# Four RMS norms of a mixer, attention and MoE trunk: 1/rms applied behind the product, transposes tile by tile

**Profile.** How to read it: one execution, slowest core, us unless ns; L and a number is a source line. 1 busy time by engine, 2 the same in 40 slices (tenths; PEclk the granted TensorE clock), 3 DMA queues, 4 the chain that set the end, 5 groups by cost and what they waited for, 6 DMA issues and landing times.

```text
span 1630.2 us, 21289 instructions
## 1 busy us (share of the span) xinstructions
PE 1534.0 (94%) x8017; PEld 1317.4 (81%) x8017; DVE 1258.2 (77%) x1012; ACT 1009.1 (62%) x862; POOL 66.8 (4%) x88
## 2 busy tenths in 40 slices
PE   6897889999899787999999999999999999999993
PEld 6896869999798676888888888888888888888883
DVE  5987555444659646788888888988888888888886
ACT  5344444343454444677777777777777777777774
POOL 3200003200010001000000000000000000000000
PEclk9998999999999898999999999999999999999997
DMA  9643439955443324899999999999999999999993
GB/s 349 215 155 117 155 103 297 353 180 201 157 156 104 116 80 172 287 384 374 388 384 352 396 384 363 397 376 363 395 382 363 394 380 366 394 383 357 395 383 131
DMA packets 211360, 476.06 MB, mean 292 GB/s; under 512 B 8081, under 2 KB 32834, under 8 KB 211312
## 3 DMA queue, kind: packets, MB, share of 16 engines
q1 hardware_dynamic: 203568, 448.82, 76.1%
q0 software_dynamic: 6304, 21.26, 3.9%
q10 hardware_dynamic: 1440, 5.31, 0.8%
HBM read 454.92 MB, written 20.45 MB: 292 GB/s over the span
## 4 chain that ended last, share of the span: by engine, by line
issue 60%; PE 32%; DVE 5%; ACT 1%; DMA 1%; POOL 0%; POOLq 0%; SPq 0%; DVEq 0%; ACTq 0%
PE bank L1316 6%; PE bank L1317 6%; PE bank L1318 6%; DVE z L962 1%; PE bank L1328 1%; PE bank L1330 1%; PE bank L1329 1%; DVE w_lo L353 1%; PE bank L1513 1%; PE bank L1512 1%; PE bank L1297 1%; PE bank L1514 1%; PE bank L1411 1%; PE bank L1476 1%; PE bank L1490 1%
## 5 line engine op out<-in xcount | busy, mean ns | idle before, releaser
L353 DVE TENSOR_TENSOR w_lo<-raw,w_hi 128x2048 fp32r<-128x2048 f32 (+1 forms) x422 | 960.6, 2287 | 273.9 <-ACT w_hi L348 273.8
L348 ACT ACTIVATE w_hi<-raw 128x2048 fp32r<-128x2048 f32 (+1 forms) x422 | 807.1, 1914 | 302.3 <-PE bank L1585 105.1
L1583 PE MATMUL bank<-w_hi,xe_hi 128*128 128x512 f32 x896 | 355.0, 396 | 1.2 <-DVE w_lo L353 0.9
L1585 PE MATMUL bank<-w_hi,xe_lo 128*128 128x512 f32 x896 | 350.0, 391 | 0.0
L1584 PE MATMUL bank<-w_lo,xe_hi 128*128 128x512 f32 x896 | 349.6, 390 | 0.0
L1316 PE MATMUL bank<-act_hi,w_hi 128*128 128x256 f32 x816 | 235.9, 289 | 7.9 <-issue 4.2
L1317 PE MATMUL bank<-act_lo,w_hi 128*128 128x256 f32 x816 | 234.2, 287 | 0.0
L1318 PE MATMUL bank<-act_hi,w_lo 128*128 128x256 f32 x816 | 234.1, 287 | 0.0
L1583 PEld LDWEIGHTS bank<-w_hi,xe_hi 128*128 128x128 f32 x896 | 168.6, 188 | 37.5 <-DVE w_lo L353 4.1
L1585 PEld LDWEIGHTS bank<-w_hi,xe_lo 128*128 128x128 f32 x896 | 168.6, 188 | 36.1
L1584 PEld LDWEIGHTS bank<-w_lo,xe_hi 128*128 128x128 f32 x896 | 168.7, 188 | 33.7
(11 more groups left out here) (248 smaller groups left out, 1247.4 us busy)
## 6 DMA issues: line engine op xcount, KB each, us to landing
raw<-in_w_gu_moe_dram SPq DMA_DIRECT2D x227, 1024.0 KB, 7.5
raw<-in_w_down_moe_dram SPq DMA_DIRECT2D x112, 1024.0 KB, 7.2
raw<-in_w_gu_dense_dram SPq DMA_DIRECT2D x22, 1024.0 KB, 5.2
raw<-in_w_in_dram SPq DMA_DIRECT2D x16, 1024.0 KB, 8.6
raw<-in_w_down_dense_dram SPq DMA_DIRECT2D x11, 1024.0 KB, 4.9
x_sorted<-stat POOLq DMA_DIRECT2D x17, 512.0 KB, 12.5
raw<-in_w_mem_kv_dram SPq DMA_DIRECT2D x8, 1024.0 KB, 6.8
raw<-in_w_out_dram SPq DMA_DIRECT2D x8, 1024.0 KB, 4.9
```

The costliest lines, as they stand in the source:

```text
L348: nc.scalar.activation(w_hi[q % SPLIT][:, 0:n], raw[q % RAW][:, 0:n], ACT.Copy).then_inc(hi_done, 1)
L353: nc.vector.tensor_tensor(w_lo[q % SPLIT][:, 0:n], raw[q % RAW][:, 0:n], w_hi[q % SPLIT][:, 0:n].bitcast(F32), ALU.subtract).then_inc(lo_d ...
L1583: mm(dst, xe_hi[:, kk, :], hi[:, k, :], start=kk == 0, stop=False)
L1585: ins = mm(dst, xe_lo[:, kk, :], hi[:, k, :], start=False, stop=kk == KD - 1)
```

**Old kernel.**

| what | before |
|---|---|
| median time of three runs | 1630.31 us |
| the profiled execution: its time, its span | 1631.95 us, 1630.2 us |
| TensorE (PE) busy | 1534.0 us, 94% of the span |
| VectorE (DVE) busy | 1258.2 us, 77% |
| ScalarE (ACT) busy | 1009.1 us, 62% |
| one `w_lo` of 128x2048 on VectorE (L353) | 2287 ns, x422 |
| one `w_hi` of 128x2048 on ScalarE (L348) | 1914 ns, x422 |
| mean granted clock of TensorE | 0.975 of full speed |

**Task.**

```python
def rms_norm(x, g):
    y = x * lax.rsqrt(jnp.mean(x * x, axis=-1, keepdims=True) + EPS)
    return y * g

for l in range(DEPTH):
    x = x + mixer_block(rms_norm(x, mix_norm_g[l]), ...)
    x = x + memory_cross_attention(rms_norm(x, xattn_norm_g[l]), mem_k, mem_v, w_q[l], w_o[l])
    h = rms_norm(x, ffn_norm_g[l])
    if l % 2 == 0:
        x = x + swiglu(h, w_gu_dense[l // 2], w_down_dense[l // 2])   # silu(h @ gate) * (h @ up) @ down
    else:
        x = x + moe_swiglu(h, w_router[l // 2], w_gu_moe[l // 2], w_down_moe[l // 2])
return rms_norm(x, final_norm_g)
```

**Modification.** Norms 2, 3, 5 and 6 (`LEAN`) no longer put rstd into `xn`: VectorE multiplies each half tile of the residual by the gain alone as soon as it has been added, and TensorE transposes it. All squares of these norms are ScalarE's. rstd is applied behind the product: in the attention as the scale of the softmax's Exp and of its maximum; in the dense FFN, where tokens lie along the free axis, by a tile that holds rstd along that axis on all partitions (a diagonal and one matmul with ones), by which VectorE multiplies gate and up; for the router by the scale of the margin's Exp, and the tokens themselves are scaled by ScalarE in place before they are split. TensorE's order changes: the transposes of the second half stand between the first and the second pair of blocks of wq; those ahead of the feed-forward parts stand inside wo and between the first matmuls of gate and up, or of the router; the first chunk of gate and up takes its pieces by halves in turn. The router's weights are split before norm 6, and the three weight pieces around norm 6 are split at other places of the streams.

```diff
...
+            def tile_squares(n, n0, c):
+
+                cols = slice(c * 512, (c + 1) * 512)
+                for t in range(NT):
+                    if t == 0:
+                        act.wait_ge(res_added, 2 * (n - 2) + c + 1)
+                    else:
+                        act.wait_ge(pair_free[(n0 + c) % 2], (n0 + c) // 2 + 1)
+                    if c:
+                        act.wait_ge(squared, SQUARED[n] + t + 1)
+                    nc.scalar.activation(squares[t], res[:, t, cols], ACT.Square,
+                                         accum_out=part[:, t, c:c + 1]).then_inc(squared, 1)
...
-                norm(norm_i)
-                norm_split(norm_i)
+                for c in range(2):
+                    tile_squares(norm_i, n0 + 2, c)
+                    norm_split(norm_i, (c,))
+                root(norm_i)
...
-                                                   scale=1.0 / 16, bias=top_neg[:, i:i + 1],
+                                                   scale=rstd16[:, t:t + 1], bias=top_neg[:, i:i + 1],
...
-                hi_upto(q0 + N_SQ - 1 + AHEAD)
+                hi_upto(q0 + N_SQ - 2 + AHEAD)
                 norm_i += 1
-                norm(norm_i)
-                norm_split(norm_i)
+                if layer:
+                    act.wait_ge(s_wr, 16)
+                    nc.scalar.activation(wr_hi[:, :, :], wr[:, :, :], ACT.Copy).then_inc(wr_split, 1)
+                preload(ACT.Sqrt)
+                for c in range(2):
+                    tile_squares(norm_i, n0, c)
+                    norm_split(norm_i, (c,))
+                    hi_upto(q0 + N_SQ - 1 + AHEAD)
+                root(norm_i)
                 if layer == 0:
 
                     q0, n0 = BASE[0]["ffn"]
                     preload(ACT.Silu)
+                    act.wait_ge(r_sum, 1)
+                    nc.scalar.activation(rstd_all, bank[4][:, 0:S], ACT.Copy).then_inc(r_all, 1)
                     for j in range(NF):
                         g = q0 + ffn_piece("gate", j)
                         hi_upto(g + AHEAD)
-                        act.wait_ge(used, g + 1)
-                        if j >= 2:
-                            act.wait_ge(f_prod, j - 1)
-                        nc.scalar.activation(f_sil[j % 2][:, :], pair[j % 2][0][:, :], ACT.Silu).then_inc(f_silu, 1)
+                        act.wait_ge(f_gate, j + 1)
+                        nc.scalar.activation(f_sil[j % 2][:, :], f_sil[j % 2][:, :], ACT.Silu).then_inc(f_silu, 1)
...
-            act.wait_ge(s_wr, 16)
-            nc.scalar.activation(wr_hi[:, :, :], wr[:, :, :], ACT.Copy).then_inc(wr_split, 1)
+            act.wait_ge(norm_r, len(LEAN))
+            for t in range(NT):
+                nc.scalar.activation(xn[:, t, :], xn[:, t, :], ACT.Copy, scale=rstd[:, t:t + 1]).then_inc(tok_scaled, 1)
+            act.wait_ge(tok_scaled, NT)
+            nc.scalar.activation(tok_hi[:, :, :], xn[:, :, :], ACT.Copy).then_inc(tok_split, 1)
             hi_upto(MOE0 + AHEAD_E - 1)
-            nc.scalar.activation(tok_hi[:, :, :], xn[:, :, :], ACT.Copy).then_inc(tok_split, 1)
             preload(ACT.Exp)
             act.wait_ge(margins, 1)
-            nc.scalar.activation(ex[:, :, :], diff[:, :, :], ACT.Exp).then_inc(r_exp, 1)
+            for t in range(NT):
+                ins = nc.scalar.activation(ex[:, t, :], diff[:, t, :], ACT.Exp, scale=rstd[:, t:t + 1])
+            ins.then_inc(r_exp, 1)
...
+            def gained(n, c, t):
+
+                cols = slice(c * 512, (c + 1) * 512)
+                nc.vector.tensor_tensor(xn[:, t, cols], res[:, t, cols], gain[:, cols], ALU.mult).then_inc(norm_x, 1)
+
+            def lean_norm(n, n0, add, second_tile, between):
+
+                i = LEAN.index(n)
+                for c in range(2):
+                    m = n0 + c
+                    dve.wait_ge(tile_out, 2 * i + c + 1)
+                    add(c, 0).then_inc(res_added, 1)
+                    if c == 1 and between is None:
+                        norm_split(n, (0,))
+                    second_tile(c)
+                    add(c, 1).then_inc(pair_free[m % 2], 1)
+                    if c == 0:
+                        dve.wait_ge(s_gain, 16 * n)
+                    dve.wait_ge(res_added, 2 * (n - 2) + c + 1)
+                    gained(n, c, 0)
+                    dve.wait_ge(pair_free[m % 2], m // 2 + 1)
+                    gained(n, c, 1)
+                    if c == 0 and between is not None:
+                        norm_split(n, (0,))
+                        between()
+                dve.wait_ge(squared, SQUARED[n] + 4)
+                nc.vector.tensor_tensor(ss, part[:, :, 0], part[:, :, 1], ALU.add).then_inc(norm_ss, 1)
+                norm_split(n, (1,))
+                dve.wait_ge(norm_sd, n + 1)
+                nc.vector.reciprocal(rstd, sd).then_inc(norm_r, 1)
+                dve.wait_ge(norm_r, i + 1)
...
+                lean_norm(norm_i, n0 + 2, add_conf, conf_second_tile, None)
+                link(nc.vector.tensor_scalar(rstd16, rstd, 1.0 / 16, None, ALU.mult))
                 lo_upto(BASE[layer]["wq"][0] + N_SQ - 1 + AHEAD)
                 for h in range(HEADS):
                     dve.wait_ge(scores, layer * HEADS + h + 1)
                     link(nc.vector.tensor_reduce(top_sum[:, 2 * h:2 * h + 2],
                                                  bank[4 + h][:, :].rearrange("p (t s) -> p t s", t=NT), AX.X, ALU.max))
-                    nc.vector.tensor_scalar(top_neg[:, 2 * h:2 * h + 2], top_sum[:, 2 * h:2 * h + 2], -1.0 / 16, None,
-                                            ALU.mult).then_inc(top, 1)
+                    nc.vector.scalar_tensor_tensor(out=top_neg[:, 2 * h:2 * h + 2], in0=top_sum[:, 2 * h:2 * h + 2],
+                                                   scalar=-1.0 / 16, in1=rstd, op0=ALU.mult,
+                                                   op1=ALU.mult).then_inc(top, 1)
...
-                add_chunks(*BASE[layer]["wo"])
+                q0, n0 = BASE[layer]["wo"]
+                lo_upto(q0 + N_SQ - 3 + AHEAD)
                 norm_i += 1
-                norm(norm_i)
-                norm_split(norm_i)
+                if layer:
+                    dve.wait_ge(wr_split, 1)
+                    nc.vector.tensor_tensor(wr_lo[:, :, :], wr[:, :, :], wr_hi[:, :, :].bitcast(F32),
+                                            ALU.subtract).then_inc(wr_split, 1)
+
+                def add_attn(c, t):
+                    cols = slice(c * 512, (c + 1) * 512)
+                    return nc.vector.tensor_tensor(res[:, t, cols], pair[(n0 + c) % 2][t][:, :], res[:, t, cols], ALU.add)
+
+                def attn_second_tile(c):
+                    if c == 0:
+                        dve.wait_ge(used, q0 + 2)
+                    else:
+                        lo_upto(q0 + N_SQ - 1 + AHEAD)
+                        dve.wait_ge(used, q0 + N_SQ)
+
+                lean_norm(norm_i, n0, add_attn, attn_second_tile, lambda: lo_upto(q0 + N_SQ - 2 + AHEAD))
                 if layer == 0:
+                    for t in range(NT):
+                        ins = nc.vector.tensor_scalar(rstd_diag[:, t * P:(t + 1) * P], ident, rstd[:, t:t + 1], None, ALU.mult)
+                    ins.then_inc(r_diag, 1)
                     q0, n0 = BASE[0]["ffn"]
+                    on_both = rstd_all.rearrange("p (b s) -> p b s", b=1).broadcast_to([P, 2, S])
+
+                    def blocks(t):
+                        return t[:, :].rearrange("p (b s) -> p b s", b=2)
+
                     for j in range(NF):
+                        lo_upto(q0 + ffn_piece("gate", j) + AHEAD)
+                        dve.wait_ge(used, q0 + ffn_piece("gate", j) + 1)
+                        if j == 0:
+                            dve.wait_ge(r_all, 1)
+                        gate, up = (blocks(t) for t in pair[(j + 1) % 2])
+                        nc.vector.tensor_tensor(blocks(f_sil[j % 2]), gate, on_both, ALU.mult).then_inc(f_gate, 1)
                         lo_upto(q0 + ffn_piece("up", j) + AHEAD)
                         dve.wait_ge(used, q0 + ffn_piece("up", j) + 1)
-                        dve.wait_ge(f_silu, j + 1)
                         if j >= 2:
                             dve.wait_ge(f_ahi, j - 1)
-                        ins = nc.vector.tensor_tensor(f_a[j % 2][:, :], pair[j % 2][1][:, :], f_sil[j % 2][:, :], ALU.mult)
+                        link(nc.vector.tensor_tensor(blocks(f_a[j % 2]), up, on_both, ALU.mult))
+                        dve.wait_ge(f_silu, j + 1)
+                        ins = nc.vector.tensor_tensor(f_a[j % 2][:, :], f_a[j % 2][:, :], f_sil[j % 2][:, :], ALU.mult)
                         ins.then_inc(f_prod, 1)
...
             dve.wait_ge(tok_split, 1)
+            lo_upto(MOE0 + AHEAD_E - 2)
             nc.vector.tensor_tensor(tok_lo[:, :, :], xn[:, :, :], tok_hi[:, :, :].bitcast(F32),
...
+            lo_upto(MOE0 + AHEAD_E - 1)
             gather_lo(0)
...
```

(102 more changed lines are left out.)

**Effect.** The edit cost 0.73% of the run time.

The changed kernel takes 1642.66 us (median of four runs, 1640.34 to 1644.35) against 1630.52 us for the kernel before (median of four, 1629.78 to 1631.59): 1.0073 of the time before, 95% interval 1.0057 to 1.0089. It is slower by some 12 us, where 8 us less were forecast.

What follows compares the result with a forecast made beforehand. Where the change acts, TensorE was taken to set the pace, stopping only at the norms. Gains of 4.4 + 2.7 + 1.3 = 8.4 us took 1630.3 to 1621.9; with unseen stalls 1622.3 us, range 1619.0 to 1627.0.

Steps and rivals of the forecast that it cites:

- the two attention norms: Attention norms: eight transposes (1.8 us) start at once, 1.4 us wait, eight inside wq; 5.1 us for 7.3, twice, 4.4 gained.
- ahead of the dense FFN: Norm before the dense FFN: nothing waits for the root, about 2 us wait for VectorE stays; 8.3 becomes 5.6, 2.7 gained.
- ahead of the experts: Layer 1 before the experts: logits some 2 us earlier, ScalarE token scaling and tok_lo precede pick; gather about 1.3 us earlier.
- a last step: Experts' part behind the gather: it keeps TensorE at nine tenths or more, so the gain before it lasts.
- The way to the other side that was named: Dense FFN, 11 rounds: two more VectorE PSUM passes not hidden, 14 us given back, 1636 us; chance of slower 0.06.
- The sum of the norms' gain: Attention norms, norm ahead of the FFN and earlier gather together: 4.4 + 2.7 + 1.3 = 8.4 us gained.

**Why the forecast of a faster kernel was wrong.**

The forecast was 1622.3 us: 4.4 us gained at the two attention norms, 2.7 ahead of the dense FFN, 1.3 ahead of the experts, and a last step: that the experts, where TensorE is busy at nine tenths or more, would hand that gain on unchanged. Measured are 1642.66 us, against 1630.52 before.

- **The step that failed is the last: that the experts' part stays as it is.** The main cause of the slower time is the place of the tiles, not the norms. The change widened the tile `small` by two columns to hold rstd/16 (1/rms times the softmax's scale), and with the allocator's rounding all tiles behind it moved by 32 bytes against the weight tiles. Each of the experts' 4032 matmuls, 227 ns apart before, then starts 232 to 235 ns behind the one ahead, and a round of one expert takes 121.65 us for 119.0: 21.2 us in eight rounds. Widening `small` to 66 columns in the kernel before, with no other edit, took 1651.5 us against 1630.2 (1.0127, interval 1.011 to 1.0144). The change with rstd/16 in two unread columns of a `small` of 64 took 1620.8 us (0.9946, interval 0.9929 to 0.9963), inside the range forecast. The two effects, +21.3 and -9.4 us, add up to the measured 1642.7 within 0.6 us (1630.2 + 21.3 - 9.4 = 1642.1).

- **Why two tiles' places matter.** It is the distance between the stationary and the moving tile. With every tile moved by 32 bytes the kernel took 1630.4 us and its experts' matmuls stayed at 227 ns; with the tiles behind `small` moved by 32, 64 or 128 bytes against the weights they were 232 to 235 ns apart. At a multiple of 512 bytes the matmuls of 512 columns were at 227 ns in every trace. No other engine is needed for it: with the weight tiles moved by 32 bytes against the activations' tiles, 30 matmuls of the output projections that ran while all other engines and the DMA were idle were 231 to 235 ns apart, for 226 or 227 before. The load of a stationary operand (188 ns in both kernels) runs during the matmul ahead of it, so both tiles are read at once. The Trainium skill, "TensorE: Matmul & The Clock Gate", Step-by-step: what each phase is for, gives TensorE two independent read ports of SBUF, one for the streamed operand and one for the weights. These runs differ from that so far as the two are not free of each other: the pace depends on how they lie to each other. What makes it so inside the chip no run shows. A distance of 256 bytes was not tried, so the rule may as well be one of 256 bytes as of 512.

- **Attention norms: right in kind, under-sized.** The forecast was that eight transposes start at once, a wait of 1.4 us follows and the other eight stand inside wq, 5.1 us for 7.3, or 2.2 gained at each norm. From the end of w_out to wq with its later transposes it was 7.3 us and is 3.4, so 3.9 us gained in layer 0; in layer 1 it was 7.4 and is 3.4. Eight transposes were put at 1.8 us and took 0.87, and the wait took 1.6. The granted clock differs (first the kernel before, with all sixteen transposes, then the changed kernel, with eight):

```profile
170.50:174.10 3.60, 3.54 (x17) 3.42 (x18) 3.33 (x7) 1.79 (x3) 0.54 (x1) 0.53 0.02 7
```

```profile
165.50:166.80 1.30, 1.16 (x10) 0.83 (x8) 0.84 (x2) 0.54 (x2) 0.00 (x0) 1.00 1.08 380
```

  Before, TensorE had waited 3.7 us and transposed at a granted clock of 0.53 of full speed, its lower level of 1.2 GHz for nearly all of it; now it comes straight from a product and runs them at 1.00, 2.4 GHz. By the Trainium skill, "TensorE: Matmul & The Clock Gate", HAM oscillation — how this bites in real kernels, idle gaps of TensorE put its clock back to the lower level; with that the trace agrees. The rows of before had 3.56 us for sixteen, and I carried that price to a place where no wait precedes them. In the softmax of layer 0 some of it is lost again: from 201 to 214 us the clock is 0.87 in the changed kernel, where the same work had 1.00 before, and from the first score matmul to w_o it takes 21.2 us for 20.0. The wait inside it is 1.7 us in both, so why the clock falls in one only is open; in layer 1 it does not.

- **Ahead of the dense FFN: the expected wait came, and another.** TensorE waits 2.3 us at 240.1 us for the gain product that stands behind a w_lo of VectorE (about 2 were forecast). Not foreseen were another 1.7 us at 256.4 us: ScalarE may split the next weight piece only once it has copied the row of 1/rms (it waits 3.9 us for it), and that row's two matmuls stand at 251.3 us, ahead of the last quarter of the first chunk of gate and up. These are the rows of VectorE's and TensorE's lines:

```profile
254.02 2.29 DVE L363 TENSOR_TENSOR w_lo<-raw,w_hi 128x2048 fp32r<-128x2048 f32 x1 [6.49 <-ACT w_hi L358]
256.36 0.39 PE L1405 MATMUL bank<-act_hi,w_hi 128*128 128x256 f32 x1 [1.74 <-DVE w_lo L363]
```

  Forecast 2.7 us, measured about 1.6: with tiles at their old places the change leads by 3.0 us at the start of w_o (214.1 for 217.1 us) and by 4.6 at the last down product of the FFN (432.3 for 436.9); it is held here against the kernel in which only the experts' tiles xe_hi and xe_lo were moved, which ran on the same chip and is the kernel before up to there. The sum had no term for the wait for that row.

- **Ahead of the experts: right in kind and near in size.** Forecast 1.3 us for the gather; w_o of layer 1 starts 9.05 us earlier in the changed kernel (597.17 for 606.22 us) and the gather 10.42 (634.97 for 645.39), so 1.4 us. With tiles at their old places, held against the kernel with xe_hi and xe_lo moved, it is 0.9 (595.84 for 604.65, then 634.16 for 643.83 us). Tokens scaled by ScalarE (2.20 us for the two passes) and tok_lo ahead of pick set it, as said.

- **The way to the other side that was named did not come.** It was that two more VectorE passes in each round of the dense FFN show, 14 us, 1636 us. They took 0.69 us each, 1.4 a round, as priced, and stayed hidden: with tiles at their old places the FFN's down products take 165.1 us from first to last for 164.9 before, while VectorE's busy share there rises from 48% to 58%. The slower time came from a place that this reasoning never looked at.

- **The sum of the norms' gain came out, its terms did not.** Forecast 8.4 us, and 9.4 measured with the tiles at their old places. The attention norms gave more than was put down for them, the norm ahead of the FFN less, and the clock took 1.2 us back in one softmax: that the sum is so near is in part luck.

**What to carry to other kernels.**

A change of a few bytes in one tile moves every tile made after it; where TensorE is the limit, look at the matmuls' durations in stages that the diff doesn't touch, and work out the tiles' starts before and after. Put new small operands into room that is there, or at the end, and keep the distance between the tiles that matmuls of 512 columns read together at a multiple of 512 bytes; this was measured for one form alone, fp32r with a new 128 x 128 stationary operand for each matmul. Price transposes by the granted clock of the place that they are moved to, and not by that of the wait behind which they stood.

**What the runs showed of the hardware that was not expected.**

- Matmuls of 512 columns with a new 128 x 128 weight load each (fp32r) are 227 ns apart at a distance of 0 modulo 512 bytes between the two tiles, and 232 to 235 ns at 32, 64 or 128: 2 to 3.5%. The slower pace shows with all other engines and the DMA idle as well. At 416 bytes the three products of a block were 231, 231 and 238 ns apart.
- Those of 256 columns go the other way. At distance 0 they were 120 ns apart, with w moved 32 bytes against act 117 ns, and the dense FFN was 5.7 us shorter: its first gate matmul to its last down block took 183.3 us for 189.0. About 1.1 us of that is its down products, of 512 columns, which also came to lie otherwise (448 for 416). This is one trace.
- A busy share and a granted clock of 1.00 hide such a loss; the count of instructions in equal windows (456 and 444 in 100 us) shows it.
